# The sample tile's last rows, gate product and norm in halves and pieces, and the last four V rows in U buffers

## The chip, the cores and the metric

The kernel runs on one core of one Trainium2 chip. The metric is the device time of one execution in microseconds (us), shown as the median of several runs. A profiled execution gives the trace that all rows below come from.

## What is computed

One decoder layer over a prompt (1024 tokens) and a sample (8 x 4 = 32 tokens), all in f32: a pooling and convolution mixer, then an expert mixer, then a gated embedding, then a last norm. What matters here is the end:

```python
u = u_tab[eidx]                      # 8 heads x 16 rows of 1024 numbers for each token
v = v_tab[eidx]
h = jax.nn.gelu(jnp.einsum('td,thkd->thk', xk, u))
coef = gate * h
h = h + jnp.einsum('thk,thkd->td', coef, v)
gate = jax.nn.sigmoid(jnp.einsum('btd,de->bte', rmsnorm(h, g_ple), w_ple_gate))
h = h + jnp.einsum('btp,pd->btd', p, w_ple_proj) * gate
y = rmsnorm(h, g_final)
```

## The kernel before

After a front stage (some 190 us) the function `experts` handles 66 blocks of 16 rows. A block is one head of a tile of 128 tokens: tiles 0 to 7 are the prompt (blocks 0 to 63), and the sample's 32 tokens are packed four heads at a time into blocks 64 and 65. Every row n = 16 b + k is an indirect gather of 128 U rows and one of 128 V rows, 512 KB each.

**Order of the work.** Each engine has its own instruction stream, written out by hand, and waits on semaphores.

- GpSimd (POOL) issues the gathers (L1032): U row n, then V row n - 20 (`V_BEHIND`), then after the last U row only V rows. U rows go round a ring of 8 buffers (`U_RING`), V rows round one of 7 (`V_RING`); the gather of V row m waits until row m - 7 has been used (L1049 to L1054).
- VectorE (DVE) takes the dot product of each U row (L1696) and adds the V rows that `VECTOR_KS` names for it (`add_rows`, L1709 to L1722). In block 65 these are k = 1, 2, 3, 5, 6, 7, 9, 10, 11, 13; for the sample they are summed in `few_sum`, 128 partitions of which four belong to a token.
- ScalarE (ACT) makes a scaled identity for every other row (`diagonal`, L1144), and TensorE (PE) adds that row to the PSUM tile `acc` by a product with it (L1596, two halves of 512 columns, each two instructions). In block 65 these are k = 0, 4, 8, 12, 14, 15.

**The end of the stream.** Tile 7's own gate product is laid between the rows of blocks 64 and 65: `gate_part` with `TURN_AT`, `GATE_AT` and `REST_AT` (L769 to L771). Its third part does nothing for this tile (L1377). In the rows of block 65 PE does part 0 ahead of row 0 and part 1 ahead of row 4. Then comes the tail for the 32 sample tokens, one step after another:

- `fold_vector_sums` (L1407): ahead of row 15 PE adds `few_sum`, folded from 128 to 32 partitions, to `acc`, after all of DVE's rows.
- DVE mixes tile 7 (L1737, `add_mixed` L1741), then adds `acc` to the sample's tokens (`add_sum`, L1705, 1024 columns).
- `gates_last` (L1412): PE turns the tokens (L1415, 8 transposes), ACT squares them and copies the turned ones out (L1280, L1283), and PE makes the gate product (L1420): two halves of 512 columns, each 8 chunks, 32 instructions.
- ACT takes the sigmoid of each half (L1289), DVE multiplies by the embedding (L1929), adds to the tokens (L1931, 1024 columns), ACT squares and sums them (L1292) and takes the root (L1295), DVE inverts (L1933) and scales (L1935), SP stores `y_sample` in one DMA of 128 KB (L1026).

Tile 7's last norm (`last_moment`, L1138 and L1141; `finish`, L1745 and L1747) and its store (L1024) lie among these steps.

Of the kernel before, what the change touches and what calls it, by code (L numbers as in the profile page):

```python
# [28 lines left out]
D = 1024  # L29
# [85 lines left out]
def flat(ap):  # L115
    return ap.rearrange("p a b -> p (a b)")
# [654 lines left out]
REST_AT = {e: (1, 4, 7) if e < N_TILES - 1 else (0, 4, 8) for e in EPILOGUE}  # L771
# [66 lines left out]
VECTOR_KS.update({PROMPT_BLOCKS: (1, 3, 5, 7, 9, 11, 13, 14), PROMPT_BLOCKS + 1: (1, 2, 3, 5, 6, 7, 9, 10, 11, 13)})  # L838
# [14 lines left out]
def experts(nc, io, M):  # L853

    with Phase(nc, "ex") as ph:
# [23 lines left out]
        few_total = ph.sb("few_total", [P, P])  # L879
        g_ffn, g_last = ph.sb("g_ffn", [P, D]), ph.sb("g_last", [P, D])  # L880
# [20 lines left out]
        few_turn = flat(turn[:, :, :])  # L901
# [31 lines left out]
        v_added, few_pled = ph.sem("v_added"), ph.sem("few_pled")  # L933
        late_in, late_turned, late_copied, late_squared = ph.sems("late_in", 2), ph.sem("late_turned"), ph.sem("late_copied"), ph.sem("late_squared")
# [16 lines left out]
        def picks(b):  # L951
            return eidx[b % KEPT] if b < PROMPT_BLOCKS else few_idx[b - PROMPT_BLOCKS]

# [14 lines left out]
        def _(sp):  # L968
# [56 lines left out]
            sp.wait_ge(y_made, NT)  # L1025
            sp.dma_start(io["y_sample"].rearrange("b s d -> (b s) d"), few_y[0:TS, :]).then_inc(stored, 16)  # L1026
            sp.wait_ge(stored, 16 * NT)

        @block.gpsimd
        def _(pool):  # L1030
            def gather(table, row, b, k, landed):
                pool.indirect_dma_start(out=row[:, :], out_offset=None, in_=table, in_offset=bass.IndirectOffsetOnAxis(  # L1032
                    ap=picks(b)[:, k:k + 1], axis=0)).then_inc(landed, 16)

            for b in range(BLOCKS + 2):
                if b < PROMPT_BLOCKS:
                    pool.wait_ge(ranked, b + 1)
                elif b == PROMPT_BLOCKS:
                    pool.wait_ge(spread_out, 1)
                for k in range(TOPK):  # L1040
                    n = b * TOPK + k
                    if b < BLOCKS:
                        if n >= U_RING:

                            pool.wait_ge(dotted, n - U_RING + 1)
                        gather(u_tab, u_row[n % U_RING], b, k, u_in[n % U_RING])
                    m = n - V_BEHIND
                    if 0 <= m < BLOCKS * TOPK:
                        if m >= V_RING:  # L1049

                            if on_vector(m - V_RING):
# [3 lines left out]
                        gather(v_tab, v_row[m % V_RING], *divmod(m, TOPK), v_in[m % V_RING])  # L1055

        @block.scalar
        def _(act):
# [174 lines left out]
            for b, (t, h) in enumerate(blocks):  # L1233
# [12 lines left out]
                for k in range(TOPK):  # L1246
# [32 lines left out]
            act.wait_ge(added, NT)  # L1279
            nc.scalar.activation(few_square[0:TS, :].rearrange("p (c e) -> p c e", c=DC), kept(N_TILES), ACT.Square,  # L1280
                                 accum_out=sum3[0:TS, N_TILES:NT]).then_inc(squared, 1)
            act.wait_ge(x2_turned, NT)
            nc.scalar.copy(flat(few_xT), few_turn[:, 0:DC * TS]).then_inc(x2_out, 1)  # L1283
            act.wait_ge(squared, NT)
            nc.scalar.activation(std3[0:TS, N_TILES:NT], sum3[0:TS, N_TILES:NT], ACT.Sqrt, scale=1.0 / D, bias=M.eps[0:TS, 0:1]).then_inc(rooted3, 1)
            for half in range(2):
                act.wait_ge(gated, 2 * N_TILES + half + 1)
                act.wait_ge(inverted3, NT)
                nc.scalar.activation(few_sig[0:TS, half * HALF_D:(half + 1) * HALF_D], acc[0:TS, half, :], ACT.Sigmoid,  # L1289
                                     scale=rstd3[0:TS, N_TILES:NT]).then_inc(sigmoid, 1)  # L1290
            act.wait_ge(x4_made, NT)
            nc.scalar.activation(few_square[0:TS, :].rearrange("p (c e) -> p c e", c=DC), kept(N_TILES), ACT.Square,  # L1292
                                 accum_out=sum4[0:TS, N_TILES:NT]).then_inc(squared4, 1)
            act.wait_ge(squared4, NT)
            nc.scalar.activation(std4[0:TS, N_TILES:NT], sum4[0:TS, N_TILES:NT], ACT.Sqrt, scale=1.0 / D, bias=M.eps[0:TS, 0:1]).then_inc(rooted4, 1)  # L1295

        @block.tensor
        def _(pe):
# [108 lines left out]
            def fold_vector_sums():  # L1407
                pe.wait_ge(v_added, vector_sums(TOPK * BLOCKS))
                for half in range(2):
                    nc.tensor.matmul(acc[0:TS, half, :], fold[:, :], few_sum[:, half * HALF_D:(half + 1) * HALF_D], start=False, stop=False)  # L1410

            def gates_last():  # L1412
                pe.wait_ge(added, NT)
                for c in range(DC):
                    last = nc.tensor.transpose(few_turn[:, c * TS:(c + 1) * TS], few_x[0:TS, c, :], M.ident[0:TS, 0:TS])  # L1415
                last.then_inc(x2_turned, 1)
                pe.wait_ge(x2_out, NT)
                for half in range(2):
                    for c in range(DC):
                        last = nc.tensor.matmul(acc[0:TS, half, :], few_xT[:, c, :], w_gate[:, c, half * HALF_D:(half + 1) * HALF_D],  # L1420
                                                start=(c == 0), stop=(c == DC - 1))
                    last.then_inc(gated, 1)
# [118 lines left out]
            for b, (t, h) in enumerate(blocks):  # L1541
# [4 lines left out]
                for k in range(TOPK):  # L1546
# [41 lines left out]
                    if b == BLOCKS - 1:  # L1588
                        if k == TOPK - 1:
                            fold_vector_sums()  # L1590
                    if on_vector(n):
                        continue
                    pe.wait_ge(diaged, tensor_sums(n + 1))
                    pe.wait_ge(v_in[n % V_RING], 16 * (n // V_RING + 1))
                    for half in range(2):
                        last = nc.tensor.matmul(acc[0:rows(t), half, :], diag[:, tensor_sums(n) % DIAGS, 0:rows(t)],  # L1596
                                                v_row[n % V_RING][:, half * HALF_D:(half + 1) * HALF_D],
                                                start=(h == 0 and k == 0), stop=(h == final and k == TOPK - 1))
                    last.then_inc(v_summed, 1)
            gates_last()  # L1600

        @block.vector
        def _(dve):
# [103 lines left out]
            def add_rows(b, k):  # L1707
                n = b * TOPK + k
                dve.wait_ge(v_in[n % V_RING], 16 * (n // V_RING + 1))  # L1709
                if b < PROMPT_BLOCKS:  # L1710
                    tokens = kept(blocks[b][0])
                    dve.wait_ge(v_added, vector_sums(n))
                    ins = nc.vector.scalar_tensor_tensor(out=tokens, in0=v_row[n % V_RING][:, :].rearrange("p (c e) -> p c e", c=DC),  # L1713
                                                         scalar=coef[b % 2][:, k:k + 1], in1=tokens, op0=ALU.mult, op1=ALU.add)
                elif vector_sums(n) == vector_sums(PROMPT_BLOCKS * TOPK):
                    dve.wait_ge(stored, 16 * (N_TILES - 1))
                    ins = nc.vector.tensor_scalar(few_sum, v_row[n % V_RING][:, :], coef[b % 2][:, k:k + 1], None, ALU.mult)
                else:
                    dve.wait_ge(v_added, vector_sums(n))
                    ins = nc.vector.scalar_tensor_tensor(out=few_sum, in0=v_row[n % V_RING][:, :], scalar=coef[b % 2][:, k:k + 1],  # L1720
                                                         in1=few_sum, op0=ALU.mult, op1=ALU.add)
                ins.then_inc(v_added, 1)  # L1722

# [192 lines left out]
            for k in VECTOR_KS[BLOCKS - 1]:  # L1916
# [3 lines left out]
            mix_half(N_TILES - 1, 1)  # L1920
            add_mixed(N_TILES - 1)
            add_sum(N_TILES)
# [3 lines left out]
            for half in range(2):  # L1926
                part = few_sig[0:TS, half * HALF_D:(half + 1) * HALF_D]
                dve.wait_ge(sigmoid, 2 * N_TILES + half + 1)
                nc.vector.tensor_tensor(part, part, few_ple[0:TS, half, :], ALU.mult).then_inc(mixed, 1)  # L1929
            dve.wait_ge(mixed, 2 * NT)  # L1930
            nc.vector.tensor_tensor(kept(N_TILES), kept(N_TILES), few_sig[0:TS, :].rearrange("p (c e) -> p c e", c=DC), ALU.add).then_inc(x4_made, 1)  # L1931
# [3 lines left out]
            nc.vector.scalar_tensor_tensor(out=few_y[0:TS, :], in0=flat(kept(N_TILES)), scalar=rstd4[0:TS, N_TILES:NT], in1=g_last[0:TS, :],  # L1935
                                           op0=ALU.mult, op1=ALU.mult).then_inc(y_made, 1)
# [56 lines left out]
```

## Time and profile before

| | us |
|---|---|
| median of 3 runs | 3112.17 (3110.44 to 3112.76) |
| the profiled execution's own time | 3109.67 |
| its span, first to last instruction | 3107.9 |
| PE, DVE, POOL, ACT busy | 2615.7, 2279.0, 2095.6, 815.0 |
| DMA queue of the gathers, share of 16 engines' span | 90.3% |
| mean granted clock of TensorE, of full speed | 0.973 |

The span is what the rows' times count in, from its start. The profiled execution's own time is 1.8 us more, and it lies 2.5 us under the median of the three other runs, so a difference of steps is worked out in the rows' times and then taken from the median. Busy shares are means over the whole span; the change touches only the last 50 us, so the page's slices tell little of it and the rows of that stretch are needed.

### The profile page before, as it was taken

How to read it: one execution, taken by the hardware profiler on the slowest of the kernel's cores; microseconds unless marked ns; L12 is line 12 of the kernel's file. 1: busy time of each engine (PE TensorE's matmuls, PEld its weight loads, DVE VectorE, ACT ScalarE, POOL GpSimd, SP SyncE). 2: the span in 40 equal slices, each digit the busy share in tenths (PEclk: the TensorE clock that was granted, in tenths of full speed). 3: DMA queues.
4: the chain of work that ended last, by engine and by line, in shares of the span. 5: the costliest groups of instructions: out<-in, count | busy, mean ns of one | idle time of the engine just before them, and what ended most of it. 6: DMA issues, size and time to landing. Idle time of an engine off the chain costs nothing.

```text
span 3107.9 us, 24817 instructions
## 1 busy us (share of the span) xinstructions
PE 2615.7 (84%) x6685; PEld 1180.4 (38%) x6685; DVE 2279.0 (73%) x5242; ACT 815.0 (26%) x1930; POOL 2095.6 (67%) x2169
## 2 busy tenths in 40 slices
PE   8989999888888867777888886799878888778877
PEld 7764444333333323333434442233323333223321
DVE  8968778898896677788877766566676778666554
ACT  2233322222222131222122222232222322222212
POOL 2226676777667677777776776677777777777773
PEclk9999999999999999989899999999999999999999
DMA  5249999999999999999999999999999999999995
GB/s 151 71 161 389 399 398 401 402 381 402 400 373 387 396 399 407 403 388 403 406 404 385 406 409 409 409 403 406 406 410 404 405 406 408 405 409 402 410 409 207
DMA packets 392240, 1167.87 MB, mean 376 GB/s; under 512 B 35834, under 2 KB 117322, under 8 KB 392102
## 3 DMA queue, kind: packets, MB, share of 16 engines
q0 software_dynamic: 304128, 1107.43, 90.3%
q1 hardware_dynamic: 87440, 58.02, 6.2%
q8 instruction: 57, 0.93, 0.1%
q10 hardware_dynamic: 533, 0.83, 0.1%
q14 instruction: 82, 0.66, 0.1%
HBM read 1160.98 MB, written 5.15 MB: 375 GB/s over the span
## 4 chain that ended last, share of the span: by engine, by line
DMA 27%; PE 25%; DVE 18%; POOL 15%; issue 8%; ACT 2%; DVEq 0%; ACTq 0%; POOLq 0%
DMA ex_v_row<-in_v_tab_dram,ex_eidx 18%; PE ex_acc L1596 14%; DMA ex_u_row<-in_u_tab_dram,ex_eidx 8%; POOL ex_u_row L1032 8%; POOL ex_v_row L1032 8%; DVE ex_u_row L1696 7%; PE ex_q L1318 4%; PE ex_turn L1374 2%; DVE m_mix L1778 1%; PE ex_q L1374 1%; PE ex_turn L1465 1%; PE ex_turn L1445 1%; DMA ex_v_row<-in_v_tab_dram,ex_few_idx 1%; DVE m_hT L1713 1%; DVE ex_same L1638 1%
## 5 line engine op out<-in xcount | busy, mean ns | idle before, releaser
L1596 PE MATMUL ex_acc<-ex_v_row,ex_diag 128*128 128x512 f32 (+1 forms) x3844 | 1864.4, 621 | 456.6 <-DMA ex_v_row<-in_v_tab_dram,ex_eidx 400.8
L1696 DVE CUSTOM_DVE_ANT_0 ex_u_row<-ex_u_row,ex_xn 128x1024 f32<-128x1024 f32 x1056 | 1259.3, 1216 | 528.5 <-DMA ex_u_row<-in_u_tab_dram,ex_eidx 496.6
L1032 POOL DMA_INDIRECT ex_u_row<-in_u_tab_dram,ex_eidx x1024 | 1000.5, 977 | 483.4 <-issue 262.7
L1596 PEld LDWEIGHTS ex_acc<-ex_v_row,ex_diag 128*128 128x128 f32 (+1 forms) x3844 | 698.1, 194 | 1534.8 <-issue 1205.2
L1032 POOL DMA_INDIRECT ex_v_row<-in_v_tab_dram,ex_eidx x1024 | 993.0, 970 | 380.9 <-issue 256.6
L1151 ACT ACTIVATE ex_diag<-m_ident,ex_coef 128x128 f32<-128x128 f32 x947 | 321.6, 393 | 627.1 <-PE ex_acc L1596 396.7
L1318 PE MATMUL ex_q<-m_mix,m_wq 128*128 128x384 f32 (+3 forms) x832 | 240.8, 445 | 5.0 <-DMA m_wq<-in_w_q_dram 3.1
L1318 PEld LDWEIGHTS ex_q<-m_mix,m_wq 128*128 128x128 f32 x832 | 144.7, 196 | 104.2 <-issue 63.9
L1065 ACT COPY ex_qT<-ex_q 128x384 f32<-128x384 f32 (+3 forms) x50 | 22.0, 440 | 336.4 <-PE ex_q L1318 336.4
L1713 DVE SCALAR_TENSOR_TENSOR m_hT<-ex_v_row,ex_coef,m_hT 128x1024 f32<-128x1024 f32 x77 | 98.7, 1281 | 0.0
L1075 ACT ACTIVATE ex_score<-ex_s,ex_rstd 128x128 f32<-128x128 f32 (+1 forms) x144 | 42.4, 363 | 203.4 <-PE ex_s L1329 203.4
L1235 ACT ACTIVATE ex_hact<-ex_hdot 128x16 f32<-128x16 f32 x66 | 14.2, 216 | 301.1 <-DVE ex_hdot L1696 301.0
L1778 DVE SCALAR_TENSOR_TENSOR m_mix<-m_mix,m_taps 128x512 f32<-128x512 f32 x120 | 90.2, 752 | 0.5
L1445 PE MATMUL ex_turn<-m_hT,m_wq 128*128 128x512 f32 x192 | 86.3, 592 | 0.0
L1696 DVE DVE_READ_ACCUMULATOR2_ANT ex_hdot<- 128x1 f32 x1056 | 85.9, 81 | 0.0
L1235 ACT ACT_TABLE_LOAD x65 | 83.4, 1283 | 1.1
L1081 ACT ACT_TABLE_LOAD x63 | 80.8, 1283 | 1.1
L1687 DVE SCALAR_TENSOR_TENSOR ex_coef<-ex_expo,ex_norm,ex_hact 128x16 f32<-128x16 f32 x64 | 15.1, 236 | 67.3 <-ACT ex_hact L1235 65.5
L1374 PE MATMUL ex_turn<-m_mix,m_wq 128*128 128x512 f32 x128 | 58.6, 601 | 0.0
L1374 PE MATMUL ex_q<-m_mix,m_wq 128*128 128x512 f32 x128 | 57.8, 594 | 0.0
L1465 PE MATMUL ex_turn<-m_mix,m_wq 128*128 128x512 f32 x128 | 57.5, 592 | 0.0
L1445 PEld LDWEIGHTS ex_turn<-m_hT,m_wq 128*128 128x128 f32 x192 | 36.5, 190 | 46.2 <-issue 46.2
(346 smaller groups left out, 1955.2 us busy)
## 6 DMA issues: line engine op xcount, KB each, us to landing
m_wq<-in_w_q_dram SPq DMA_DIRECT2D x36, 512.0 KB, 15.3
ex_u_row<-in_u_tab_dram,ex_eidx POOLq DMA_INDIRECT x1024, 10.7
ex_v_row<-in_v_tab_dram,ex_eidx POOLq DMA_INDIRECT x1024, 10.8
fr_w<-in_w_in_dram SPq DMA_DIRECT2D x12, 512.0 KB, 4.3
m_wq<-in_w_in_dram SPq DMA_DIRECT2D x12, 512.0 KB, 15.6
m_wq<-in_w_out_dram SPq DMA_DIRECT2D x8, 512.0 KB, 15.4
m_mix<-in_w_ple_gate_dram SPq DMA_DIRECT2D x8, 512.0 KB, 14.1
out_y_prompt_dram<-m_wq SPq DMA_DIRECT2D x7, 512.0 KB, 6.5
```

The costliest lines, as they stand in the source:

```text
L1032: pool.indirect_dma_start(out=row[:, :], out_offset=None, in_=table, in_offset=bass.IndirectOffsetOnAxis(ap=picks(b)[:, k:k + 1], axis=0)) ...
L1081: nc.scalar.activation(expo[r % KEPT][:, :], shift[r % 2][:, :], ACT.Exp, accum_out=norm[r % KEPT][:, :]).then_inc(exped, 1)
L1151: nc.scalar.activation(diag[:, n % DIAGS, 0:rows(t)], pattern[:, :], ACT.Copy, scale=coef[b % 2][:, k:k + 1]).then_inc(diaged, 1)
L1235: nc.scalar.activation(hact[b % 2][:, :], hdot[b % 2][:, :], ACT.Gelu_apprx_tanh).then_inc(gelued, 1)
L1318: last = nc.tensor.matmul(q_ps[:, out:out + cols], wq[:, load % WQ_RING, c, :], xg[:, c, at:at + cols], start=(c == 0), stop=(c == DC - 1))
L1374: last = nc.tensor.matmul(gate_out[:, :], x2T[:, c, :], w_gate[:, c, cols], start=(c == 0), stop=(c == DC - 1))
L1445: last = nc.tensor.matmul(late_bank[n % 2], wq[:, (LOADS_IN + n) % WQ_RING, c, :], late_h[:, c, :], start=(c == 0), stop=(c == DC - 1))
L1465: last = nc.tensor.matmul(late_bank[n % 2], wq[:, (LOADS_OUT + n) % WQ_RING, k, :], late_mix[:, k, :], start=(k == 0), stop=(k == DC - 1))
L1596: last = nc.tensor.matmul(acc[0:rows(t), half, :], diag[:, tensor_sums(n) % DIAGS, 0:rows(t)], v_row[n % V_RING][:, half * HALF_D:(half + ...
L1696: nc.vector.tensor_tensor_reduce(out=u_row[n % U_RING][:, :], in0=u_row[n % U_RING][:, :], in1=xn[:, :], scale=1.0, scalar=0.0, op0=ALU.mu ...
L1713: ins = nc.vector.scalar_tensor_tensor(out=tokens, in0=v_row[n % V_RING][:, :].rearrange("p (c e) -> p c e", c=DC), scalar=coef[b % 2][:, ...
L1778: nc.vector.scalar_tensor_tensor(out=u, in0=src, scalar=tap[:, j:j + 1], in1=u, op0=ALU.mult, op1=ALU.add).then_inc(late_tapped, 1)
```

## The change

V rows 1052 to 1055 (block 65, k = 12 to 15) land in the U buffers 4 to 7, which wait for the U row's dot product alone. DVE gets 11 rows of block 65 (k = 1, 2, 3, 5, 6, 8, 9, 11, 12, 14, 15) and PE five (0, 4, 7, 10, 13); row 15 is added in two halves of 512 columns, and each half is folded by PE behind all of PE's own rows and added to the tokens by DVE as it comes. The tokens are turned in two halves; the gate product goes in pieces of 512, 256 and 256 columns, first all pieces' first four chunks (the second turn behind the first piece's), then their last four. `add_mixed` and `last_moment` of tile 7 move behind the sample's sum and its first norm. The last norm's sum of squares goes in a first half (ACT) and a second (DVE), with the root's table loaded ahead of it; the gain is multiplied in before the norm, and the output goes in two halves, one scaled by DVE and one by ACT, with a DMA each.

```diff
-REST_AT = {e: (1, 4, 7) if e < N_TILES - 1 else (0, 4, 8) for e in EPILOGUE}
+REST_AT = {e: (1, 4, 7) if e < N_TILES - 1 else (0, 2, 3) for e in EPILOGUE}
...
-PROMPT_BLOCKS + 1: (1, 2, 3, 5, 6, 7, 9, 10, 11, 13)})
+PROMPT_BLOCKS + 1: (1, 2, 3, 5, 6, 8, 9, 11, 12, 14, 15)})
+ROWS = BLOCKS * TOPK
+LAST_ROWS = U_RING // 2
+PIECES = (slice(0, HALF_D), slice(HALF_D, 3 * HALF_D // 2), slice(3 * HALF_D // 2, D))
...
+        few_gates = [acc[0:TS, 0, :], acc[0:TS, 1, 0:HALF_D // 2], s_ps[0:TS, 0:HALF_D // 2]]
...
+        def v_home(m):
+            if m < ROWS - LAST_ROWS:
+                return v_row[m % V_RING], v_in[m % V_RING], 16 * (m // V_RING + 1)
+            return u_row[m % U_RING], u_in[m % U_RING], 16 * (ROWS // U_RING + 1)
...
-            sp.wait_ge(y_made, NT)
-            sp.dma_start(io["y_sample"].rearrange("b s d -> (b s) d"), few_y[0:TS, :]).then_inc(stored, 16)
+            for half in range(2):
+                cols = slice(half * HALF_D, (half + 1) * HALF_D)
+                sp.wait_ge(few_made[half], 1)
+                sp.dma_start(io["y_sample"].rearrange("b s d -> (b s) d")[:, cols], few_y[0:TS, cols]).then_inc(stored, 16)
...
-                        if m >= V_RING:
+                        if m >= ROWS - LAST_ROWS:
+                            pool.wait_ge(dotted, m + 1)
+                        elif m >= V_RING:
...
             sigmoid_half(N_TILES - 1, 1)
-            last_moment(N_TILES - 1)
...
+            for half in range(2):
+                act.wait_ge(x2_turned, NT + half)
+                nc.scalar.copy(few_xT[:, half * DC // 2:(half + 1) * DC // 2, :], ...)
+                if half == 0:
+                    act.wait_ge(added, NT + 1)
+                    nc.scalar.activation(few_square[0:TS, :], kept(N_TILES), ACT.Square, accum_out=sum3[0:TS, N_TILES:NT])
             act.wait_ge(squared, NT)
             nc.scalar.activation(std3[0:TS, N_TILES:NT], sum3[0:TS, N_TILES:NT], ACT.Sqrt, ...)
+            last_moment(N_TILES - 1)
+            act.wait_ge(inverted3, NT)
+            few_sigmoids(0)
+            few_sigmoids(1)
             act.wait_ge(x4_made, NT)
+            nc.scalar.activation(few_square[0:TS, PIECES[0]], flat(kept(N_TILES))[:, PIECES[0]], ACT.Square, accum_out=few_moment[:, 0:1])
+            few_sigmoids(2)
+            nc.scalar.activation(few_moment[:, 2:3], M.eps[0:TS, 0:1], ACT.Sqrt)
+            act.wait_ge(few_biased, 1)
+            act.wait_ge(squared4, NT + 1)
+            nc.scalar.activation(std4[0:TS, N_TILES:NT], few_moment[:, 1:2], ACT.Sqrt, scale=1.0 / D, bias=few_bias[:, 0:1])
+            act.wait_ge(inverted4, NT)
+            act.wait_ge(few_gained, len(PIECES))
+            nc.scalar.activation(few_y[0:TS, HALF_D:D], few_y[0:TS, HALF_D:D], ACT.Copy, scale=rstd4[0:TS, N_TILES:NT])
...
             def fold_vector_sums():
-                pe.wait_ge(v_added, vector_sums(TOPK * BLOCKS))
                 for half in range(2):
+                    pe.wait_ge(v_added, vector_sums(ROWS - 1) + half + 1)
...
+                pe.wait_ge(sigmoid, 2 * (N_TILES - 1) + 1)
+                turn_half(0)
                 pe.wait_ge(x2_out, NT)
+                piece(0, 0)
+                turn_half(1)
+                piece(1, 0)
+                piece(2, 0)
+                pe.wait_ge(x2_out, NT + 1)
+                for p in range(len(PIECES)):
+                    piece(p, 1).then_inc(gated, 1)
...
+            def add_last_row():
+                row, landed, count = v_home(ROWS - 1)
+                dve.wait_ge(landed, count)
+                dve.wait_ge(v_added, vector_sums(ROWS - 1))
+                for half in range(2):
+                    cols = slice(half * HALF_D, (half + 1) * HALF_D)
+                    nc.vector.scalar_tensor_tensor(out=few_sum[:, cols], in0=row[:, cols], ...).then_inc(v_added, 1)
...
-            for k in VECTOR_KS[BLOCKS - 1]:
+            for k in VECTOR_KS[BLOCKS - 1][:-1]:
                 add_rows(BLOCKS - 1, k)
                 if k == 1:
                     mix_half(N_TILES - 1, 0)
-            mix_half(N_TILES - 1, 1)
+                if k == 9:
+                    mix_half(N_TILES - 1, 1)
+            add_last_row()
+            for half in range(2):
+                cols = slice(half * HALF_D, (half + 1) * HALF_D)
+                dve.wait_ge(v_summed, tensor_sums(ROWS) + half + 1)
+                nc.vector.tensor_tensor(few_tokens[:, cols], few_tokens[:, cols], acc[0:TS, half, :], ALU.add).then_inc(added, 1)
             add_mixed(N_TILES - 1)
-            add_sum(N_TILES)
             invert3(N_TILES)
             finish(N_TILES - 1)
...
+            for p, cols in enumerate(PIECES):
+                dve.wait_ge(sigmoid, 2 * N_TILES + p + 1)
+                nc.vector.tensor_tensor(few_sig[0:TS, cols], few_sig[0:TS, cols], few_ple[...], ALU.mult)
+                nc.vector.tensor_tensor(few_tokens[:, cols], few_tokens[:, cols], few_sig[0:TS, cols], ALU.add).then_inc(x4_made, 1)
+                if p == 1:
+                    few_gain(0)
+                    few_gain(1)
+                    dve.wait_ge(squared4, NT)
+                    nc.vector.tensor_scalar(few_bias[:, :], few_moment[:, 0:1], 1.0 / D, EPS, ALU.mult, ALU.add)
+            nc.vector.tensor_tensor_reduce(out=few_square[0:TS, HALF_D:D], in0=few_tokens[:, HALF_D:D], in1=few_tokens[:, HALF_D:D],
+                                           accum_out=few_moment[:, 1:2])
+            few_gain(2)
+            nc.vector.reciprocal(rstd4[0:TS, N_TILES:NT], std4[0:TS, N_TILES:NT])
+            nc.vector.tensor_scalar(few_y[0:TS, 0:HALF_D], few_y[0:TS, 0:HALF_D], rstd4[0:TS, N_TILES:NT], None, ALU.mult).then_inc(few_made[0], 1)
```

`few_gain(p)` multiplies piece p of the tokens by the last gain into `few_y`; `few_sigmoids(p)` is the sigmoid of piece p.

## Rows read from the trace of the kernel before

**Rows 1.** The page's part on DMA queues: packets, MB, share of 16 engines
```profile
q0 software_dynamic: 304128, 1107.43, 90.3%
```
**Rows 2.** Chain of waits, its last 35 us: start, us, what
```profile
3072.98 5.20 PE ex_acc L1596 x8
...
3079.89 1.73 PE ex_acc L1596 x4
...
3082.89 1.15 ACT ex_u_row L1280 x2
...
3084.34 13.94 PE ex_acc L1420 x32
...
3103.76 0.16 DVE ex_rstd L1933
```
**Rows 3.** Timeline of POOL, gathers of rows 1047 and 1055: start, us, idle before
```profile
3059.77 0.94 POOL L1032 DMA_INDIRECT ex_v_row<-in_v_tab_dram,ex_few_idx  x1 [2.50 <-PE ex_acc L1596]
...
3070.95 1.48 POOL L1032 DMA_INDIRECT ex_v_row<-in_v_tab_dram,ex_few_idx  x1 [0.30 <-issue]
```
**Rows 4.** Line 1032 from 3070.5 to 3072: the last two gathers and their landing
```profile
L1032 POOL DMA_INDIRECT ex_v_row<-in_v_tab_dram,ex_few_idx x2: 1475/1506/1537, 3069.1 to 3071.0; - x2
...
DMA to landing us min/median/max: 5.8/6.0/6.3
```
**Rows 5.** Timeline of DVE: rows 10 and 11, and its last, 13
```profile
3070.34 2.67 DVE L1720 SCALAR_TENSOR_TENSOR m_wq<-ex_v_row,ex_coef,m_wq 128x1024 f32<-128x1024 f32 x2 [0.50 <-DMA ex_v_row<-in_v_tab_dram,ex_few_idx]
3074.12 1.28 DVE L1720 SCALAR_TENSOR_TENSOR m_wq<-ex_v_row,ex_coef,m_wq 128x1024 f32<-128x1024 f32 x1 [1.11 <-DMA ex_v_row<-in_v_tab_dram,ex_few_idx]
```
**Rows 6.** Stretches of PE: us, busy (instructions), granted clock, DMA share, GB/s
```profile
3066.97:3068.88 1.91, 1.88 (x4) 1.00 0.91 332
3068.88:3072.98 4.10, 0.00 (x0) 0.98 1.02 375
3072.98:3076.30 3.32, 3.32 (x5) 0.51 0.81 318
...
3084.34:3098.28 13.94, 13.92 (x32) 1.00 0.10 39
```
**Rows 7.** Timeline of PE: products of 256 columns, row 8, the sample's transposes
```profile
18.22 3.72 PE L451 MATMUL fr_gate<-fr_xT,fr_w 128*128 128x256 f32 x16 [0.21 <-ACT m_hT L328]
...
3067.00 1.88 PE L1596 MATMUL ex_acc<-ex_v_row,ex_diag 128*32 128x512 f32 x4 [2.04 <-DMA ex_v_row<-in_v_tab_dram,ex_few_idx]
...
3082.91 0.68 PE L1415 MATMUL ex_turn<-m_ident,ex_score 32*128 32x32 f32 x8 [1.30 <-DVE ex_score L1705]
```
**Rows 8.** Groups by line and shape, DVE: count, busy us, mean ns, idle before
```profile
L1778 DVE SCALAR_TENSOR_TENSOR m_mix<-m_mix,m_taps 128x512 f32<-128x512 f32 x120 | 90.2, 752 | 0.5
...
L1775 DVE TENSOR_SCALAR m_mix<-m_mix,m_taps 128x512 f32<-128x512 f32 x4 | 2.2, 542 | 0.0
...
L1929 DVE TENSOR_TENSOR ex_u_row<-ex_u_row,ex_lists 32x512 f32<-32x512 f32 x2 | 1.4, 680 | 12.3 <-ACT ex_u_row L1289 12.3
...
L733 DVE TENSOR_TENSOR m_hT<-m_hT,fr_gate 128x256 f32<-128x256 f32 x2 | 0.8, 420 | 1.6 <-PE fr_gate L590 1.6
```
**Rows 9.** Groups by line and shape, ACT: count, busy us, mean ns, idle before
```profile
L1212 ACT ACTIVATE m_mix<-m_hT,m_vec 128x512 f32<-128x512 f32 x8 | 5.3, 707 | 0.0
...
L1065 ACT COPY ex_qT<-ex_q 128x160 f32<-128x160 f32 x16 | 4.7, 292 | 51.4 <-PE ex_q L1318 51.4
...
L1289 ACT ACT_TABLE_LOAD x1 | 1.3, 1283 | 0.3 <-DVE ex_rstd L1727 0.3
...
L331 ACT ACTIVATE fr_sig<-fr_gate 128x256 f32<-128x256 f32 x1 | 0.4, 383 | 0.7 <-PE fr_gate L451 0.7
...
L1295 ACT ACTIVATE ex_std<-ex_sum,m_eps 32x1 f32<-32x1 f32 x1 | 0.3, 294 | 0.0
```
**Rows 10.** Timeline of SP: eight issues in a row, and the last store
```profile
1853.07 3.67 SPq L1011 DMA_DIRECT2D m_mix<-in_w_ple_gate_dram  x8
...
3105.24 0.33 SPq L1026 DMA_DIRECT2D out_y_sample_dram<-ex_u_row  x1
```

More of the change, by code:

```diff
@@ L1054, in _ @@
                                 pool.wait_ge(v_summed, tensor_sums(m - V_RING + 1))
-                        gather(v_tab, v_row[m % V_RING], *divmod(m, TOPK), v_in[m % V_RING])
+                        row, landed, _ = v_home(m)
+                        gather(v_tab, row, *divmod(m, TOPK), landed)
         @block.scalar
@@ L1284, in _ @@
             act.wait_ge(squared, NT)
             nc.scalar.activation(std3[0:TS, N_TILES:NT], sum3[0:TS, N_TILES:NT], ACT.Sqrt, scale=1.0 / D, bias=M.eps[0:TS, 0:1]).then_inc(rooted3, 1)
[L1286 to L1290, printed above, removed]
@@ L1291, in _, with few_sigmoids @@
-            act.wait_ge(x4_made, NT)
[L1292 to L1295, printed above, removed]
+            last_moment(N_TILES - 1)
+            def few_sigmoids(p):
+                act.wait_ge(gated, 2 * N_TILES + p + 1)
+                nc.scalar.activation(few_sig[0:TS, PIECES[p]], few_gates[p], ACT.Sigmoid, scale=rstd3[0:TS, N_TILES:NT]).then_inc(sigmoid, 1)
@@ L1708, in add_rows @@
                 n = b * TOPK + k
-                dve.wait_ge(v_in[n % V_RING], 16 * (n // V_RING + 1))
+                row, landed, count = v_home(n)
+                dve.wait_ge(landed, count)
                 if b < PROMPT_BLOCKS:
@@ L1925, in _, with few_gain @@
             dve.wait_ge(p_out, NT + 4)
[L1926 to L1931, printed above, removed]
+            def few_gain(p):
+                dve.wait_ge(x4_made, NT + p)
+                nc.vector.tensor_tensor(few_y[0:TS, PIECES[p]], few_tokens[:, PIECES[p]], g_last[0:TS, PIECES[p]], ALU.mult).then_inc(few_gained, 1)
+            for p, cols in enumerate(PIECES):
+                half, at = divmod(cols.start, HALF_D)
+                dve.wait_ge(sigmoid, 2 * N_TILES + p + 1)
+                nc.vector.tensor_tensor(few_sig[0:TS, cols], few_sig[0:TS, cols], few_ple[0:TS, half, at:at + cols.stop - cols.start],
+                                        ALU.mult).then_inc(mixed, 1)
+                dve.wait_ge(mixed, 2 * N_TILES + p + 1)
+                nc.vector.tensor_tensor(few_tokens[:, cols], few_tokens[:, cols], few_sig[0:TS, cols], ALU.add).then_inc(x4_made, 1)
[3 more added lines that the diff above has]
+                    dve.wait_ge(squared4, NT)
+                    nc.vector.tensor_scalar(few_bias[:, :], few_moment[:, 0:1], 1.0 / D, EPS, ALU.mult, ALU.add).then_inc(few_biased, 1)
+            dve.wait_ge(x4_made, N_TILES + len(PIECES))
+            nc.vector.tensor_tensor_reduce(out=few_square[0:TS, HALF_D:D], in0=few_tokens[:, HALF_D:D], in1=few_tokens[:, HALF_D:D], scale=1.0,
+                                           scalar=0.0, op0=ALU.mult, op1=ALU.add, accum_out=few_moment[:, 1:2]).then_inc(squared4, 1)
+            few_gain(2)
             dve.wait_ge(rooted4, NT)
```

63 lines of the change are left out of this document (35 added, 28 removed).

## The prediction

> **What bounds the kernel now.** The page's queue part comes first: the gathers keep 16 DMA engines busy for 90.3% of the span [rows 1], so nothing ahead of the last gathers can be won by touching DVE or PE. The change leaves all of that alone; it touches what follows the last rows. So I read the end of the chain of waits next. It leaves the gathers when row 12 of block 65 has landed (3072.98 us), and from there runs through PE's rows, the fold, row 15, the sample's sum, square, gate product and norm [rows 2]. Third, the landings: the last gather starts at 3070.95 and lands 5.8 us later, at 3076.75 [rows 3, 4]. PE is through with row 15 only at 3081.62 [rows 2], so 4.87 us lie between the last landing and the end of the sum. Then 1.27 us for the addition, 1.45 until the product starts at 3084.34, 13.94 for the product (to 3098.28), and 6.96 until the store is issued at 3105.24 [rows 2, 10]. These four stretches are what the change works on. The store's own time to the span's end (2.66 us) stays.
>
> **The two edits that do nothing.** REST_AT moves part 1 of tile 7's gate from k = 4 to k = 2, but rows 1, 2 and 3 of block 65 are DVE's, so PE still does part 0, row 0, part 1, row 4; the third part is empty. Cost 0. The last four V gathers no longer wait for a V buffer. Now the gather of row 1047 is the last that waits for one (2.50 us, for PE's row 0), and the change keeps that wait; the last gather has 0.30 us of issue ahead of it and no wait [rows 3]. So the landings stay. The bound on the loss side is 0, as the dot products that the U buffers wait for come long before the V rows; on the gain side one step of POOL's stream, some 1.2 us, should a wait bite in other executions. I take 0 and keep 1.2 for the range. What the edit does buy is freedom: rows 7 and 10 can go to PE without a gather waiting for them.
>
> **From the last landing to the product.** (1) The split: DVE now adds rows 12, 14 and 15, PE has 7, 10 and 13. Row 10 comes at 3070.34, row 13 at 3074.12: there DVE starts them now, on their landing [rows 5]. PE needs 1.73 for a row, 3.5 at most if its clock is low, so it is through by 3077.6 and the fold finds it idle. DVE's row 14 lands at about 3075.4 (6.3 us after 3069.1 [rows 4]) and takes 1.28, to 3076.7: row 15 starts on its landing. (2) Row 15 in halves of 0.752 each (the same form of 512 columns [rows 8]): 3077.5 and 3078.3. (3) The fold of a half is two instructions of the form of which a row's four take 1.73 [rows 2], so 0.86, plus 0.16 until the last is out: 3078.55 and 3079.4. (4) DVE adds a half in 0.68 [rows 8]: 3079.25 and 3080.1. (5) Four of the eight transposes, at most 0.42 of 0.68 [rows 7], then ACT's copy of 128 columns, some 0.29 (160 columns take 0.292 [rows 9]), and 0.1 for the steps between: the product starts at 3080.05. Before it was 3084.34: **4.3 us gained**, 2.4 of it because PE no longer has row 14, the fold and row 15 behind the last landing, the rest from halves and from the square, which now stands behind the first copy.
>
> **The product.** Piece 0 is 16 instructions of 512 columns at 0.43. Pieces 1 and 2 are 32 of 256 columns; sixteen such took 3.72 us, 0.223 each without the last one's end [rows 7], against 0.215 for half a large one. 6.89 + 7.13, the second turn 0.35 and the end 0.16 make 14.5, against 13.94 [rows 2]. It ends at 3094.55: **0.6 us given back**.
>
> **What is queued beside it.** ACT's second copy waits for the second turn (3083.9); behind it on ACT stand, in order, a table load and root (1.28 + 0.29), tile 7's square (1.25) and root (0.29), and the sigmoid's table (1.28): free at about 3088.7. Piece 0 is ready at about 3091. So 2.3 us of cover; if it goes, each us behind it lengthens the end. DVE's `add_mixed` (1.22) and `finish` (0.15 + 1.28) end at about 3089, and SP has issued tile 7's store by then, ahead of the sample's two on its queue and 9 us before they come. Cost 0, and no gain either: `add_mixed` was hidden under PE's rows before.
>
> **From the product to the store.** Piece 1 is ready at 3092.8, its sigmoid at 3093.2, product and addition (0.42 each for 256 columns [rows 8]) at 3094.05. Then DVE has gain 0 (0.68), gain 1 (0.42) and the bias (0.17): free at 3095.4. The last piece's sigmoid (0.383 [rows 9]) is ready at 3095.0, so DVE is 0.4 late. Multiply and add 0.85, the second half's square sum 0.77: 3097.0. Root 0.294 [rows 9] to 3097.35, reciprocal 0.16 [rows 2] behind gain 2 (0.42), to 3097.6; then DVE's half 0.542 [rows 8] and ACT's 0.707 [rows 9], to 3098.15 and 3098.35. SP issues the first store at 3098.2, the second 0.46 later, as eight in a row took 3.67 [rows 10]: 3098.64. From the product's end that is 4.1 us against 6.96: **2.9 us gained**. The root's table is loaded while DVE works: 1.283 [rows 9] and a first root of 0.2 from 3095.0 are done at 3096.5, 0.5 us before they are needed.
> The Trainium skill (ScalarE: Activation LUTs, What ACT_TABLE_LOAD costs) speaks against this cover: it puts a drain of about 1.38 us behind each load, 2.66 us in all. By that figure the root would start some 0.9 us later and the whole be worth 5.7 us, an estimate; the trace disagrees, as the root of the last norm now starts 0.01 us behind its load, and I go by the row.
>
> **The sum.** 4.3 - 0.6 + 2.9 = 6.6 us, in the profiled execution's times (span 3107.9 to 3101.3, own time 3109.67 to 3103.1). That execution lies 2.5 us under the median of the three others; nothing in the steps depends on that, so from the median: 3112.17 - 6.6 = 3105.6. A measurement of this kernel can tell about 0.2%, 6.2 us, from no change, so the forecast stands just beyond that line.
>
> **Rivals.** *A, the clock.* After 4.10 us without work PE got row 12 at 1.2 GHz, and for 3.32 us its instructions took twice their time [rows 6]; then 2.4 GHz came back while it worked. In the change PE has longer holes: row 7 has landed when row 4 ends at 3064.96 (2.04 us ahead of row 8 [rows 7]) and is done at 3066.7, row 10 comes at 3070.34, and between its three rows, the fold and the turns it idles again. If such a low stretch falls on fold and turns (+0.9) or on the start of the product (half of 3.3, +1.7), the gain is 4.0 to 5.7, time 3106.5 to 3108.2. For it: the holes, of which the first (3.6 us) is near the 4.10 that did it. Against: the holes behind row 10 are 2 us at most, and the hole of 2.04 us ahead of row 8 left the clock at 1.00 [rows 6, 7]. 18%.
> That the clock falls when PE is idle and comes back only after sustained work is what the Trainium skill says (TensorE: Matmul & The Clock Gate, Part 1); the trace agrees, 0.98 before row 12 and 0.51 in it.
> *B, the last gathers come earlier.* In executions where a V buffer's wait bites late, the edit frees it: up to one step more, 3104.4. Against: no wait in the trace. 10%.
> *C, slower.* The product at 1.2 GHz throughout: 13.94 more, net 3112.17 + 7.3 = 3119.5. It decides from the point where more than 13.2 us of the product run low, that is nearly half of its then 28 us. Against: the low stretch seen ended while PE worked, and the whole product of before ran at 1.00 [rows 6]. 3%.
> *D, the change does less than it says:* the sum is gated by the landing, but the end gains little, because DVE's extra small steps (the gains, the bias, halves) and the second store come last. Bounds: DVE late by 0.4 as counted, up to 1.5 with every step 0.1 longer. Time 3106.7. 12%.
>
> **How the numbers follow.** Forecast 57%: its own range, 5.8 to 7.6 us gained (steps between engines of 0.02 to 0.1 us some twenty times, the landing +-0.3), is 3104.6 to 3106.4. To hold 8 in 10 the range takes in B at its low end and most of A: 3103.6 to 3108.8; the rest of the width is the scatter of 2.3 us that the runs of before show. Chances by 6.2 us: of the forecast's 0.57 some three quarters lie beyond (0.42), with B's 0.10 that is 0.52; A, D and the rest of the forecast give 0.45 within; C 0.03 slower.
>
> **What would show it.** Right: the last gather's start and landing within 0.5 us of the old ones; two fold pairs, the first some 0.8 us behind the last landing; the product's start 3.3 us behind it (before 7.6); 48 product instructions in 14.5 us at 1.00; the second store 4.1 us behind the product's end; a root that starts on DVE's square sum and not on its table. Wrong: a granted clock near 0.5 in fold or product; the sigmoids of the sample waiting for ACT's own queue; a different wait ahead of the gather of row 1047; or a last landing that moved by more than 1 us, which the steps can't explain.

## The result, and the profile after

| | before | changed |
|---|---|---|
| median, lowest to highest (15 runs each) | 3110.44 (3108.11 to 3113.79) | 3103.49 (3101.11 to 3107.61) |
| profiled execution, its span | 3109.67, 3107.9 | 3104.06, 3102.3 |
| ratio of the times | | 0.9977, 95% interval 0.9969 to 0.9985 |

The change is worth 6.95 us between the medians; the interval of the ratio, times 3110.44, runs from 4.7 to 9.6 us. The forecast was a gain of 6.6 us and a time of 3105.6 (3103.6 to 3108.8): the gain between the medians fits, the time lies 0.1 us under the range. The three runs from which the level was taken had a median of 3112.17; the fifteen have 3110.44.

The chain of waits of the changed kernel (start, us, what), the part that answers to [rows 2]:

```profile
3068.17 6.20 DMA ex_u_row<-in_v_tab_dram,ex_few_idx
3074.37 0.14 issue
3074.50 3.59 PE ex_acc L1634 x4
3078.09 2.01 PE ex_acc L1438 x4
3080.11 0.00 issue
3080.11 0.41 PE ex_turn L1445 x4
3080.52 0.02 issue
3080.55 0.27 ACT m_mix L1296
...
3080.86 3.62 PE ex_acc L1450 x8
3084.48 0.36 PE ex_turn L1445 x4
...
3088.41 3.45 PE ex_acc L1450 x8
3091.86 0.02 issue
3091.89 0.02 ACTq L1307
3091.90 0.03 issue
3091.93 1.28 ACT L1308
3093.21 0.01 issue
3093.22 0.69 ACT ex_u_row L1308
```

Two things are not in the forecast's sum. PE spends 3.59 us on row 13, twice the usual time, and goes from it straight into the fold. And at 3091.93, when piece 0 of the product is ready, ACT first loads the sigmoid's table for 1.28 us; the chain then goes through DVE's queue to the end. Rows of the timeline (start, us, engine, line, operation) show both ends of the tail:

```profile
3070.88 0.93 POOL L1045 DMA_INDIRECT ex_u_row<-in_v_tab_dram,ex_few_idx  x1 [0.30 <-issue]
...
3075.68 1.28 DVE L1760 SCALAR_TENSOR_TENSOR m_wq<-ex_u_row,ex_coef,m_wq 128x1024 f32<-128x1024 f32 x1 [1.17 <-DMA ex_u_row<-in_v_tab_dram,ex_few_idx]
...
3077.06 1.41 DVE L1770 SCALAR_TENSOR_TENSOR m_wq<-ex_u_row,ex_coef,m_wq 128x512 f32<-128x512 f32 x2
3077.89 2.22 PE L1438 MATMUL ex_acc<-m_wq,ex_fold 128*32 128x512 f32 x4
...
3091.93 1.28 ACT L1308 ACT_TABLE_LOAD   x1 [3.81 <-PE ex_acc L1450]
...
3093.41 1.89 PE L1450 MATMUL ex_s<-m_mix 128*32 128x256 f32 x8
...
3096.53 1.28 ACT L1317 ACT_TABLE_LOAD   x1
...
3097.11 0.40 DVE L1989 TENSOR_TENSOR ex_u_row<-ex_u_row,ex_lists 32x256 f32<-32x256 f32 x1
...
3097.82 0.20 ACT L1317 ACTIVATE ex_few_moment<-m_eps 32x1 f32<-32x1 f32 x1
...
3099.79 0.80 SPq L1039 DMA_DIRECT2D out_y_sample_dram<-ex_u_row  x2
```

The last gather starts at 3070.88, as before at 3070.95 [rows 3], and the trace has it landed 6.0 us later, at 3076.88. DVE is in row 14 until 3076.96 and starts row 15 at 3077.06, 0.18 us behind its landing; its first half is done at about 3077.8, and the fold starts behind row 13, at 3078.09. The product ends at 3093.41 + 1.89 = 3095.30, and DVE takes up the last piece only at 3097.11. So the tail can be cut into three stages that every trace shows, each free of what happened ahead of it:

| us | last landing to product | product | product's end to span's end | sum |
|---|---|---|---|---|
| before | 7.59 | 13.92 | 9.64 | 31.15 |
| changed | 3.98 | 14.44 | 7.00 | 25.42 |
| forecast of the changes | -4.3 | +0.6 | -2.9 | -6.6 |
| measured changes | -3.61 | +0.52 | -2.64 | -5.73 |

### The profile page after: what moved, and what is told of

It reads as the page before. It is cut to its first block, busy times and chain, and to the rows that moved or that the text cites. A ratio compares the mean times of both kernels' runs of the same rounds, so it can differ in the third digit from the quotient of the medians.

```text
span 3102.3 us, 24859 instructions
## 1 busy us (share of the span) xinstructions
PE 2611.9 (84%) x6697; PEld 1175.6 (38%) x6697; DVE 2283.0 (74%) x5254; ACT 815.6 (26%) x1933; POOL 2091.5 (67%) x2169
## 4 chain that ended last, share of the span: by engine, by line
DMA 28%; PE 26%; DVE 16%; POOL 15%; issue 8%; ACT 1%; POOLq 0%; DVEq 0%; ACTq 0%
DMA ex_v_row<-in_v_tab_dram,ex_eidx 19%; PE ex_acc L1634 15%; DMA ex_u_row<-in_u_tab_dram,ex_eidx 8%; POOL ex_v_row L1045 8%; POOL ex_u_row L1045 8%; DVE ex_u_row L1735 6%; PE ex_q L1346 4%; PE ex_turn L1402 2%; PE ex_q L1402 1%; DVE m_mix L1827 1%; PE ex_turn L1485 1%; PE ex_turn L1505 1%; DMA ex_v_row<-in_v_tab_dram,ex_few_idx 1%; DVE m_hT L1753 1%; DVE ex_same L1677 1%
## 5 line engine op out<-in xcount | busy, mean ns | idle before, releaser
L1634 PE MATMUL ex_acc<-ex_v_row,ex_diag 128*128 128x512 f32 x3836 | 1862.0, 621 | 455.6 <-DMA ex_v_row<-in_v_tab_dram,ex_eidx 397.9
L1634 PEld LDWEIGHTS ex_acc<-ex_v_row,ex_diag 128*128 128x128 f32 x3836 | 695.8, 194 | 1533.8 <-issue 1203.6
```

## The experiments

All are edits of the changed kernel, except the two that are the kernel before. The stages are worked out from each trace as above; one time of one run says little here, as executions of one kernel differ by some 5 us (the seven single runs `e1_swap` to `e7_oldsum` took 3101.43 to 3107.04). Landings are read to 0.1 us.

**The wait that carries the table load.**

```diff
             def few_sigmoids(p):
                 act.wait_ge(gated, 2 * N_TILES + p + 1)
+                if p == 0:
+                    act.wait_ge(inverted3, NT)
...
-            act.wait_ge(inverted3, NT)
             few_sigmoids(0)
```

> The changed kernel with the two waits ahead of the sample's first sigmoid in the other order, so that the sigmoid's table load waits for the inverse norm (met at 3086.9 us in the changed kernel's trace) and not for the gate product. Theory (the load of 1.28 us stands behind PE's piece 0 and delays DVE's queue, which sets the end): from the product's end to the span's end 7.0 us falls to 5.7, the load starts some 5 us before piece 0 is ready. Rival (the last piece sets the end and DVE's queue has slack): that stretch stays at 7.0 although the load moves.

The sigmoid's table load in the kernel before:

```profile
3084.75 1.28 ACT L1289 ACT_TABLE_LOAD   x1 [0.26 <-DVE ex_rstd L1727]
```

and the timeline of this run:

```profile
3089.86 1.28 ACT L1310 ACT_TABLE_LOAD   x1
...
3093.60 0.68 ACT L1310 ACTIVATE ex_u_row<-ex_acc,ex_rstd 32x512 f32<-32x512 f32 x1 [2.46 <-PE ex_acc L1451]
...
3095.13 1.89 PE L1451 MATMUL ex_s<-m_mix 128*32 128x256 f32 x8
...
3097.06 0.47 ACT L1310 ACTIVATE ex_u_row<-ex_s,ex_rstd 32x256 f32<-32x256 f32 x1 [0.52 <-PE ex_s L1451]
...
3097.62 0.40 DVE L1990 TENSOR_TENSOR ex_u_row<-ex_u_row,ex_lists 32x256 f32<-32x256 f32 x1
```

The load has gone 3.7 us ahead of the sigmoid, and DVE takes the last piece 0.60 us behind the product's end (3097.62 against 3097.02), in place of 1.81. The last stage is 5.78 us against 7.00. In all three traces the load waits for what the wait written second names. Before, the order was gate product, then inverse norm, and the load started at 3084.75, behind the norm; the change wrote them the other way round, and the load waited for the product. The theory holds, though the load starts 3.7 us ahead and not some 5: 1.2 us lost by the order of two lines.

**PE kept at work in the holes.**

```diff
+BUSY = {7: 4, 10: 2, 13: 1}
...
                     last.then_inc(v_summed, 1)
+                    if b == BLOCKS - 1 and k in BUSY:
+                        pe.wait_ge(sigmoid, 2 * N_TILES)
+                        for _ in range(BUSY[k]):
+                            nc.tensor.matmul(q_ps[0:TS, :], M.ident[:, 0:TS], w_gate[:, 0, 0:HALF_D], start=True, stop=True)
```

> The changed kernel with products of a constant into an unused PSUM bank put on PE behind rows 7, 10 and 13 of block 65 (4, 2 and 1 of them, some 3.4, 1.7 and 0.9 us), which fills the holes; nothing reads them. Theory (the low clock on row 13 and the fold costs some 0.5 us): granted clock 1.00 from 3066 us on, the fold's four instructions in 1.9 instead of 2.2 us and started at DVE's first half of row 15, last landing to product start 3.4 to 3.6 us instead of 4.0. Rival (DVE's row 15 sets this stretch alone): the clock is 1.00 and the stretch stays at 4.0. If the added products run into the rows they delay them, and the stretch grows.

Stretches of PE (us, busy, instructions, granted clock, DMA share, GB/s), first of the changed kernel, from the end of row 7 to the product's end:

```profile
3066.70:3070.57 3.87, 0.01 (x2) 1.00 1.00 318
3070.57:3073.03 2.46, 2.45 (x4) 0.74 1.01 381
3073.03:3074.50 1.47, 0.00 (x0) 0.50 0.95 379
3074.50:3078.09 3.59, 3.59 (x5) 0.50 0.43 175
3078.09:3080.11 2.02, 2.02 (x6) 0.88 0.00 0
...
3080.86:3095.30 14.44, 14.44 (x52) 1.00 0.09 38
```

then of the one with the added products, and of the changed kernel's twin `a_same` (below), with DVE's row 15 and the product's start in the twin:

```profile
3066.00:3083.81 17.81, 15.68 (x40) 1.00 0.68 241
```

```profile
3068.07:3071.60 3.53, 3.53 (x4) 0.53 0.97 363
...
3072.56:3074.44 1.88, 1.87 (x4) 1.00 0.72 268
3074.44:3078.95 4.51, 2.31 (x9) 1.00 0.01 4
```

```profile
3075.48 1.42 DVE L1770 SCALAR_TENSOR_TENSOR m_wq<-ex_u_row,ex_coef,m_wq 128x512 f32<-128x512 f32 x2 [0.48 <-DMA ex_u_row<-in_v_tab_dram,ex_few_idx]
...
3078.95 3.62 PE L1450 MATMUL ex_acc<-m_mix 128*32 128x512 f32 x8 [0.36 <-ACT m_mix L1296]
```

With the added products the clock stays at 1.00 and the first stage is 3.47 us against 3.98. But the twin, without them, had its low stretch on row 10 alone, where PE has time, and needs 3.48. Nor is all of the 0.5 us the clock's: in these two traces DVE starts row 15 on its landing, in the changed kernel's 0.18 us behind it, held by row 14. From DVE's start of row 15 to the product's start it is 3.80 us in the changed kernel's trace, and 3.46 or 3.47 in the seven others that keep the halves and the split of the rows, with added products or without. So the low clock costs this stage 0.33 us in the one trace in which it reaches the fold, and nothing in the others, though row 13 ran low in two of them too (`e1_swap`, `e6_oldnorm`). The forecast of this run, some 0.5 us for the clock, was too high by the 0.18. The low clock never reached the product.

**All V rows in V buffers.**

```diff
-LAST_ROWS = U_RING // 2
+LAST_ROWS = 0
```

> The changed kernel with all V rows in the ring of seven V buffers again, so that the gathers of rows 1052 to 1055 wait for rows 1045 to 1048. Theory (the new home brings nothing, since POOL's own issue of 1.24 us each comes later than those rows' use): no wait ahead of the last four gathers above the 0.30 us of issue, last gather at 3070.9 plus or minus 0.5, time as the changed kernel. Rival (the new home is what lets rows 7 and 8 be used late): the last gathers wait 0.5 to 1.5 us for rows 1047 or 1048, and everything behind is later by as much.

```profile
3065.41 0.94 POOL L1045 DMA_INDIRECT ex_v_row<-in_v_tab_dram,ex_few_idx  x1 [0.30 <-issue]
3066.65 1.14 POOL L1045 DMA_INDIRECT ex_v_row<-in_v_tab_dram,ex_few_idx  x1 [0.30 <-issue]
3068.09 1.51 POOL L1045 DMA_INDIRECT ex_v_row<-in_v_tab_dram,ex_few_idx  x1 [0.30 <-issue]
3069.91 0.94 POOL L1045 DMA_INDIRECT ex_v_row<-in_v_tab_dram,ex_few_idx  x1 [0.30 <-issue]
```

No wait ahead of any of the last four, a first stage of 3.59 us and a last of 6.96. The last gather starts at 3069.91, earlier than the 3070.9 plus or minus 0.5 of the forecast and not later. The new home of the rows brings nothing in this trace, not even with rows 7 and 10 on PE.

**Another split of the rows.**

```diff
-PROMPT_BLOCKS + 1: (1, 2, 3, 5, 6, 8, 9, 11, 12, 14, 15)})
+PROMPT_BLOCKS + 1: (1, 2, 3, 5, 6, 7, 9, 10, 11, 13, 15)})
```

> The changed kernel with block 65 split another way: DVE rows 1, 2, 3, 5, 6, 7, 9, 10, 11, 13, 15, PE rows 0, 4, 8, 12, 14. Theory (the fold has to find PE idle at the last landing): row 14 lands at about 3075.6 and keeps PE until 3077.4 at 2.4 GHz, or 3079.1 at 1.2 GHz, so last landing to product start is 4.0 us at the high clock and 5.0 to 5.3 at the low one. Rival (the split does not matter): 4.0 us at either.

```profile
3073.29 6.03 PE L1634 MATMUL ex_acc<-ex_u_row,ex_diag 128*32 128x512 f32 x8 [3.81 <-DMA ex_u_row<-in_v_tab_dram,ex_few_idx]
...
3076.97 1.41 DVE L1770 SCALAR_TENSOR_TENSOR m_wq<-ex_u_row,ex_coef,m_wq 128x512 f32<-128x512 f32 x2 [1.22 <-DMA ex_u_row<-in_v_tab_dram,ex_few_idx]
3079.15 1.88 PE L1438 MATMUL ex_acc<-m_wq,ex_fold 128*32 128x512 f32 x4
```

DVE has its first half at 3077.7, but PE is in row 14 until 3079.15: the first stage is 4.87 us. That is 0.9 us more than in the changed kernel's trace and 1.4 more than in the twin's, a little under the 5.0 to 5.3 forecast for the low clock. The granted clock was 0.59 over rows 12 and 14 here, so the trace shows this split together with the low clock; what it costs at the high one was not measured.

**Two pieces of 512 columns**, with the first gain right behind the first addition and the second behind the square sum.

```diff
-PIECES = (slice(0, HALF_D), slice(HALF_D, 3 * HALF_D // 2), slice(3 * HALF_D // 2, D))
+PIECES = (slice(0, HALF_D), slice(HALF_D, D))
...
-                if p == 1:
+                if p == 0:
                     few_gain(0)
-                    few_gain(1)
...
-            few_gain(2)
+            few_gain(1)
```

> The changed kernel with two pieces of 512 columns in place of 512, 256 and 256, and the first gain right behind the first addition. Theory (the third piece brings little while the sigmoid's table load stands behind piece 0): the product takes 14.3 instead of 14.4 us, the load lies under piece 1, and from the product's end to the span's end it is 6.5 us against 7.0: a gain of 0.6. Rival (smaller last pieces are what shortens the tail): 7.6 us or more.

```profile
3093.77 0.14 DVE L1994 TENSOR_SCALAR ex_few_bias<-ex_few_moment 32x1 f32<-32x1 f32 x1 [0.53 <-ACT ex_u_row L1314]
```

The last stage is 7.19 us, the product 14.40. Neither number was right: ACT takes the sigmoid of piece 1 ahead of its square of piece 0, and DVE's bias waits for that square (idle until 3093.77, with 0.53 us) ahead of the multiplication. This says only that three pieces end about 0.2 us earlier than two with this order of gains and bias and the load in the way; with the load moved it was not tried.

**The last norm as before** (square of 1024, root with its load behind it, one scaling, one store); the lines put in, without those taken out:

```diff
+            act.wait_ge(x4_made, N_TILES + len(PIECES))
+            nc.scalar.activation(few_square[0:TS, :], kept(N_TILES), ACT.Square, accum_out=sum4[0:TS, N_TILES:NT])
+            nc.scalar.activation(std4[0:TS, N_TILES:NT], sum4[0:TS, N_TILES:NT], ACT.Sqrt, ...)
...
+            nc.vector.scalar_tensor_tensor(out=few_y[0:TS, :], in0=flat(kept(N_TILES)), scalar=rstd4[...], in1=g_last[0:TS, :], ...)
```

> The changed kernel with the last norm of the sample as before: one square of 1024 columns on ACT, root with its table load behind it, one scaling with the gain on DVE, one store. Theory (splitting the norm brings some 2 us): from the product's end to the span's end 9.1 us against 7.0. Rival (the new queueing on DVE and the second store eat most of it): 7.0 to 8.0 us.

```profile
3093.14 0.40 DVE L1982 TENSOR_TENSOR ex_u_row<-ex_u_row,ex_lists 32x256 f32<-32x256 f32 x1
```

The last stage is 8.27 us, 1.27 more than in the changed kernel and not 2.1; it lies above the rival's 7.0 to 8.0 as well. Here DVE multiplies the last piece at 3093.14, 0.81 us behind the product's end at 3092.33; in the changed kernel 1.81 us. The gains and the bias that the split norm puts on DVE's queue cost 1.0 us there. The table load has made that queue late: in `e1_swap`, with the load moved and the same gains and bias, DVE takes the last piece 0.60 us behind the product's end.

**Row 15, fold and addition whole.**

```diff
-                for half in range(2):
...
+                nc.vector.scalar_tensor_tensor(out=few_sum[:, :], in0=row[:, :], ..., in1=few_sum[:, :], ...).then_inc(v_added, 1)
...
-                    pe.wait_ge(v_added, vector_sums(ROWS - 1) + half + 1)
+                    pe.wait_ge(v_added, vector_sums(ROWS))
...
+            dve.wait_ge(v_summed, tensor_sums(ROWS) + 2)
+            nc.vector.tensor_tensor(few_tokens, few_tokens, flat(acc[0:TS, :, :]), ALU.add).then_inc(added, 1)
```

> The changed kernel with row 15, the fold and the sample's addition whole again (1024 columns, one instruction each on DVE; both halves folded behind it), the split of the rows and all else kept. Theory (the halves bring 1.2 us, the split of rows the rest): last landing to product start 5.2 us against 4.0 in the changed kernel and 7.6 before. Rival (PE's clock, not the halves, sets this stretch): 4.0 to 4.5 at the high clock.

5.68 us, where 5.2 was forecast: the halves bring 1.7 us (5.68 - 3.98), or 2.0 counted from DVE's start of row 15 against the traces in which the clock costs nothing (5.45 - 3.47), and the split of the rows, with the square moved behind the first copy, the other 1.9 of 3.6 (7.59 - 5.68).

**REST_AT as before.**

```diff
-REST_AT = {e: (1, 4, 7) if e < N_TILES - 1 else (0, 2, 3) for e in EPILOGUE}
+REST_AT = {e: (1, 4, 7) if e < N_TILES - 1 else (0, 4, 8) for e in EPILOGUE}
```

> The changed kernel with REST_AT as before (0, 4, 8). PE's instructions stand in the same order with either value. Theory (the edit does nothing): the time of the changed kernel, 3103.5 us, within what two medians of one kernel differ by (some 1 us), and the difference to before 6 to 8 us, as with the changed kernel. Rival (it moves gate work): a PE order that differs, and a time off by over 1.5 us. The same runs of before show how far a median of few runs lies from one of many: 3108 to 3113.

PE's instructions are the same ones in the same order. Median 3103.05 us (8 runs), before 3110.99 (12 runs), ratio 0.9976, interval 0.9965 to 0.9986: the changed kernel's result again. Its trace has the stages 3.48, 14.43 and 6.92, 24.83 in all.

**The kernel before, twice more.**

> The kernel before once more, for its trace alone. Theory (the scatter of 5 us between executions arises ahead of the last landing, and the tail is fixed): the last landing lies anywhere from 3074 to 3079 us, and from it to the span's end it is 31.2 plus or minus 0.5 us. Rival (the tail itself scatters): the landing stays at 3076.8 plus or minus 0.5 and the tail moves.

> As b_one, a further execution. If before's last landings lie later on the mean than the changed kernel's (3074.2 to 3080.3 in nine traces of it and its variants), the change also moves what lies ahead; if they spread over the same stretch, the difference of the medians beyond the tail's 5.7 to 6.3 us is scatter.

The last landing lay at 3076.64 and 3077.64 us, and from it to the span's end it was 31.26 and 31.16 us, as in the first trace 31.15. In these three traces of before the tail is fixed to 0.1 us; what differs between them lies ahead of it. The changed kernel's is less so: 25.42 in its own trace and 24.83 in its twin's. The changed kernel and its variants, which differ from it little up to there, had their last landings from 3074.2 to 3080.3, with a mean of 3076.3 over ten traces (`best` among them). The three of before have a mean of 3077.0. From the start of the gather of row 1047, which waits for PE's row 0, to the start of the last gather it is 11.4 us on the mean of either group, and in no trace of before does one of the last four gathers wait for a buffer.

**A version of its own**: the other order of waits and the added products together.

> e1_swap and e2_clock together: the sigmoid's table load ahead of piece 0, and PE kept at work in the holes between rows 7, 10 and 13. Theory (both terms add): last landing to product start 3.5 us, product 14.4, product end to span end 5.8, together 23.7 us against 25.4 in the changed kernel's trace and 31.15 before; median some 1.5 us below the changed kernel's, 8.5 below before. Rival (the added products delay row 10 or 13, or the last landing moves with them): landing to product over 3.7, and no gain on the changed kernel in the median.

Median 3101.77 us (10 runs), before 3109.97 (14 runs), ratio 0.9974, interval 0.9965 to 0.9984. The stages are 3.66, 14.43 and 5.73 us, 23.82 in all, 1.6 less than in the changed kernel's trace; 3.5 was forecast for the first and 23.7 in all. The chain of waits now passes from the product's end to the last piece without a stop:

```profile
3086.69 5.17 PE ex_acc L1452 x16
3091.86 0.02 issue
3091.89 0.47 ACT ex_u_row L1311
```

By its traces it is the best of them, and the median lies 1.7 us under the changed kernel's. The two intervals overlap, and the medians were taken at different times, so the times alone don't show it. What it gains over the changed kernel comes from the order of waits: of its 1.6 us, 1.27 are in the last stage. The rest is the 0.33 us of low clock in the changed kernel's trace: from DVE's start of row 15 to the product it is 3.47 here, as in the traces without added products. These keep the clock at 1.00 in both traces that have them, and all eight without them have a low stretch on PE's last rows; but of the six of these that keep the halves and the split of the rows, it cost the stage time in one.

## Why the prediction was right and wrong

**The step that failed is the level.** "... so from the median: 3112.17 - 6.6 = 3105.6." The text had the two levels in front of it, 3112.17 and the profiled execution's 3109.67, and said that nothing in the steps depended on the difference; the time did. The fifteen runs have 3110.44, the first three among them. From there 6.6 us less is 3103.84, 0.35 above what was measured. The runs shown spread over 2.3 us and those of fifteen over 5.7. The range was laid round one level, and its end on the fast side allowed only 2 us, of which the level's error alone took 1.7. That 6.6 came so near the 6.95 between the medians is in part luck: the steps that it was added up from gave 5.73 to 6.32 in the traces, and the rest is not explained by any of them.

**The sum, by its terms.** 6.6 us were forecast, 5.73 measured between the two traces, 6.32 to the twin's, 6.95 between the medians. *The landings stay:* right. No gather of the last four waited, and neither of the two edits said to do nothing did anything (`a_same`, `e3_vring`). *First stage, 4.3:* 3.61, and 4.1 in the twin's trace. It took 3.98 us where 3.30 was reckoned. Of the 0.68 between, 0.18 is row 15, which did not start on its landing but behind row 14, 0.33 the low clock, and the other 0.17 steps between engines. The text had PE through with row 13 by 3077.6 even at the low clock, so that the fold finds it idle; it was through at 3078.09, 0.3 us behind DVE's first half. *Product, +0.6:* +0.52, at 1.00. *Last stage, 2.9:* 2.64, by two errors that nearly cancel. The first store came 4.49 us behind the product's end and not 3.65, because of the table load (3.28 with the load moved, in `e1_swap`); and from that store to the span's end it was 2.51 us, where 3.1 was reckoned (0.44 until the second, then 2.66 as before).

**The cover on ACT** was said to be 2.3 us with the sigmoid's load inside it. ACT was idle for 3.81 us ahead of piece 0, as the load had not run: it waited for that piece. With the load moved the cover was 2.46 us, so its size was right and the load's place wrong. The prediction placed it by the order of the work in the text and did not ask which wait it would carry. The sign "a root that starts on DVE's square sum and not on its table" held, with the table loaded and a first root done at 3098.02, and the norm's own root started on the square sum at 3098.78. In the kernel before, the load stood right ahead of the root:

```profile
3102.14 1.28 ACT L1295 ACT_TABLE_LOAD   x1
3103.43 0.29 ACT L1295 ACTIVATE ex_std<-ex_sum,m_eps 32x1 f32<-32x1 f32 x1
```

The Trainium skill (ScalarE: Activation LUTs, What ACT_TABLE_LOAD costs) puts a drain of 1.38 us behind each load; the trace again disagrees, with the first root starting at 3097.82, 0.01 us after its load of 1.28 from 3096.53.

**The rivals.** A, the clock, came in part: the low stretch fell on row 13 and the first fold, and cost 0.33 us, not 0.9 to 2.6, as it ended before the product. B, the last gathers earlier by an edit: no trace shows it, as none of the last four waited in any of before's three, though the whole landing moved by more than that from one execution to the next. C, slower: nowhere; every product ran at 1.00. D, that DVE's small steps come last: partly right as a mechanism, wrong in its cause. With the load in the way DVE took the last piece 1.81 us behind the product's end; without it 0.60, of which 0.47 is the sigmoid's own time, so it was late by almost nothing.

**Open.** The tail explains 5.7 to 6.3 us, the medians say 6.95 with an interval of 4.7 to 9.6. That leaves 0.6 to 1.2 us, and the two other comparisons leave 1.6 and 0.9: 7.94 between the medians against 6.32 in the tail for the twin, 8.20 against 7.33 for the last version. The traces show no step of the change that could bring them, as the stretch from the gather of row 1047 to the last gather is as long in both groups. Whether they are scatter or the landing truly comes earlier, three traces of before and ten of the others can't tell: their landings overlap.

## What to carry to other kernels

Take the level of a forecast from as many runs as there are, and let the range hold the distance between the median and the profiled execution; the difference can be right and the time still miss. When a new wait is put ahead of an activation that needs another table, look which of its waits the load gets: the one that is met early must be the one on the load. A tail is best measured from the last landing of its data: there the three traces of before repeat to 0.1 us and the changed kernel's and its twin's to 0.6, while whole times scatter by 5.

## What the runs showed of the hardware

A low stretch of TensorE's clock can outlast the return of work. In the changed kernel the clock fell to 1.2 GHz while PE was in row 10, after an idle hole of 3.86 us, and stayed there through row 10's second half, a hole of 1.48 us, all of row 13 and the first part of the fold, to about 3078.5; before, it was low over row 12 alone and back while PE went on into row 14 [rows 6]. That an idle TensorE loses its clock and gets it back by sustained work is the Trainium skill's account (TensorE: Matmul & The Clock Gate, Part 1), and both traces agree with it. Two stores of 64 KB, issued one behind the other, were through 2.43 to 2.51 us after the first one's issue in nine traces. The single one of 128 KB took 2.60 to 2.66 us in the three traces of before, but 2.31 in `e6_oldnorm`, so that two are quicker than one is not shown.
